# Differential attention's probabilities times values: three single-pass products of halves per key block in place of full-precision products per query block

## The edit

The products of probabilities and values are split as the weight units are. The probabilities transposed and v transposed are each kept as a high half (rounded to float32r by ACT's copy) and a low half (the difference, by DVE). For each key block a, one matmul takes all queries that see it: columns from 128a to 511, so widths of 512, 384, 256 and 128. There are three products for each key block, 12 matmuls in all.

The new semaphore order: `pt_done` is now counted by DVE when the low half of a block is written, so both the outputs and the transposes that reuse a PSUM bank wait for DVE's subtraction. The first two counts come from DVE (`start_dve`), and not from ACT. DVE's four subtractions of head g-1 stand behind `weights_lo(g, "q")` and ahead of `take(g, "k")`; for the last head they stand after its gate unit. The subtraction for v transposed (`v_tok_lo`) is the last thing in DVE's iteration of head g and now frees the bank `mixed`; `v_tok` has one slot and not two.

```diff
+class SplitTurns:
+    def __init__(self, c, ctx, att):
+        self.hi, self.lo = (sb(name, [P, NT, S], F32R) for name in ("pt_hi", "pt_lo"))
+    def start_dve(self, dve):
+        dve.sem_inc(self.att.pt_done, self.att.turns)
+    def block(self, halves, n):
+        return halves[:, 0:n + 1, n * P:(n + 1) * P]
+    def turned(self, n):
+        return self.att.turn[n % self.att.turns][:, 0:(n + 1) * P].rearrange("p (a q) -> p a q", q=P)
+    def take_hi(self, act, g):
+        act.wait_ge(self.att.outs, g + 1)
+        for n in range(NT):
+            act.wait_ge(self.att.turned, 2 * NT + g * NT + n + 1)
+            act.activation(self.block(self.hi, n), self.turned(n), ACT.Copy).then_inc(self.hi_done, 1)
+    def take_lo(self, dve, g, blocks):
+        for n in blocks:
+            dve.wait_ge(self.hi_done, g * NT + n + 1)
+            dve.tensor_tensor(self.block(self.lo, n), self.turned(n), self.block(self.hi, n).bitcast(F32),
+                              ALU.subtract).then_inc(self.att.pt_done, 1)
+    def outputs(self, pe, g, v_hi, v_lo):
+        pe.wait_ge(self.att.pt_done, self.att.turns + (g + 1) * NT)
+        pe.wait_ge(self.att.y_free, g + 1)
+        for a in range(NT):
+            to = self.att.out[0][:, a * P:]
+            pe.matmul(to, v_hi[:, a, :], self.hi[:, a, a * P:], start=a == 0, stop=False)
+            pe.matmul(to, v_hi[:, a, :], self.lo[:, a, a * P:], start=False, stop=False)
+            mm = pe.matmul(to, v_lo[:, a, :], self.hi[:, a, a * P:], start=False, stop=a == NT - 1)
+        mm.then_inc(self.att.outs, 1)
...
-    v_tok = sb("v_tok", [P, 2, NT, P])
+    v_hi, v_lo = (sb(name, [P, NT, P], F32R) for name in ("v_tok_hi", "v_tok_lo"))
...
         def outputs(g):
-            pe.wait_ge(v_done, g + 1)
-            att.outputs(pe, g, lambda kt, e: v_tok[:, g % 2, kt, :])
+            pe.wait_ge(mixed_free, 2 * g + 1)
+            pt.outputs(pe, g, v_hi, v_lo)
...
         def take_v_tok(g):
             act.wait_ge(v_turned, g + 1)
-            act.activation(v_tok[:, g % 2], mixed[:], ACT.Copy).then_inc(mixed_free, 1)
-            act.wait_ge(mixed_free, 2 * g + 1)
-            act.sem_inc(v_done, 1)
+            act.activation(v_hi[:], mixed[:], ACT.Copy).then_inc(v_hi_done, 1)
...
-                att.take_transposes(act, g - 1)
+                pt.take_hi(act, g - 1)
...
+        def v_tok_lo(g):
+            dve.wait_ge(v_hi_done, g + 1)
+            dve.tensor_tensor(v_lo[:], mixed[:].rearrange("p (n d) -> p n d", d=P), v_hi[:].bitcast(F32),
+                              ALU.subtract).then_inc(mixed_free, 1)
...
             take(g, "q", q[:, g % 2, :])
             if g > 0:
                 weights_lo(g, "q")
+            if g > 0:
+                pt.take_lo(dve, g - 1, range(NT))
             take(g, "k", k_[:, g % 2, :])
...
                 steps.steps_to_sums(dve)
             if g == H - 1:
                 take_gate(g)
+            v_tok_lo(g)
+        pt.take_lo(dve, H - 1, range(NT))
         normed_output(H - 1)
```

More of the change, by code:

```diff
@@ L1355, with __init__ @@
 class Attention:
-    def __init__(self, c, ctx, keys, maps, dv, scale, bias, turns=2, places=None, banks=None):
+    def __init__(self, c, ctx, keys, maps, dv, scale, bias, turns=2, places=None, banks=None, turned=True):
         sb, ps, sem = local(c, ctx)
@@ L1375, in __init__ @@
         if places is None:
-            places = ([[sb(f"s{par}_{m}", [P, at * P]) for m in range(maps)] for par in range(2)], sb("pt", [P, at, P]))
+            places = ([[sb(f"s{par}_{m}", [P, at * P]) for m in range(maps)] for par in range(2)], sb("pt", [P, at, P]) if turned else None)
         self.s, self.pt = places
@@ L1468, in outputs @@
             mm.then_inc(self.outs, 1)
+class SplitTurns:
+    def __init__(self, c, ctx, att):
+        sb, ps, sem = local(c, ctx)
+        self.c, self.att = c, att
+        self.hi, self.lo = (sb(name, [P, NT, S], F32R) for name in ("pt_hi", "pt_lo"))
+        self.hi_done, self.lo_done = sem("pt_hi"), sem("pt_lo")
+    def start_dve(self, dve):
[23 more added lines that the diff above has]
+        mm.then_inc(self.att.outs, 1)
 class GatedTiles:
@@ L1990, in branch_programs @@
     att = Attention(c, ctx, [(0, n + 1) for n in range(NT)], 2, 1, 64.0 ** -0.5,
-                    lambda n: mask[:, (NT - 1 - n) * P:], banks=banks)
+                    lambda n: mask[:, (NT - 1 - n) * P:], banks=banks, turned=False)
+    pt = SplitTurns(c, ctx, att)
     q, k_, v = sb("q", [P, 2, S]), sb("k", [P, 2, S]), sb("v", [P, 2, S])
-    v_tok = sb("v_tok", [P, 2, NT, P])
+    v_hi, v_lo = (sb(name, [P, NT, P], F32R) for name in ("v_tok_hi", "v_tok_lo"))
+    v_hi_done = sem("v_tok_hi")
     minus = sb("minus", [P, LINE])[:, 0:NT]
@@ L1998, in branch_programs @@
     gated, normed_done, h_hi_done, h_lo_done = sem("gated"), sem("normed"), sem("h_hi"), sem("h_lo")
-    v_turned, squared, total, rstd_done, y_done, hi_done, lo_done, chain, scaled, v_done = (
+    v_turned, squared, total, rstd_done, y_done, hi_done, lo_done, chain, scaled = (
         sem("v_turned"), sem("squared"), sem("total"), sem("rstd"), sem("y"), sem("y_hi"), sem("y_lo"),
-        sem("vector_chain"), sem("scaled"), sem("v_tok"))
+        sem("vector_chain"), sem("scaled"))
     normed = [att.s[0][m][:, n * S:(n + 1) * S] for m in range(2) for n in range(2)]
@@ L2160, in high @@
             act.activation(c.h_hi[:, k, :], normed[k % 4], ACT.Copy).then_inc(h_hi_done, 1)
-        att.start_act(act)
         for g in range(H):
@@ L2188, in scalar @@
                     weights_hi(n, "dt")
-        att.take_transposes(act, H - 1)
+        pt.take_hi(act, H - 1)
         square(H - 1)
@@ L2284, in vector @@
                 att.start_dve(dve)
+                pt.start_dve(dve)
                 lam.subtract(dve)
```

## What the kernel has to compute

```
p = softmax(q1 k1) - lam * softmax(q2 k2)          # per head, 512 x 512, causal
out = einsum('bhqk,bhke->bhqe', p.astype(vh.dtype), vh)   # all in float32
```

## Where the time went without the edit

| what | value |
|---|---|
| median of 3 runs | 2590.55 us (2590.28, 2590.55, 2590.93) |
| span of the profiled execution, first to last instruction | 2589.1 us |
| runs' times less that span | 1.2 to 1.8 us |
| mean granted clock of TensorE over the span | 0.998 |
| busy: PE, PEld, DVE, ACT | 99%, 82%, 54%, 45% |
| DMA | 252.14 MB, mean 97 GB/s |

### Profiler output for the unedited kernel

How to read it: one execution, slowest core, us unless ns; L and a number is a source line. 1 busy time by engine, 2 the same in 40 slices (tenths; PEclk the granted TensorE clock), 3 DMA queues, 4 the chain that set the end, 5 groups by cost and what they waited for, 6 DMA issues and landing times. The chain is left out here.

```text
span 2589.1 us, 35828 instructions
## 1 busy us (share of the span) xinstructions
PE 2560.2 (99%) x12682; PEld 2115.5 (82%) x12682; DVE 1398.5 (54%) x2481; ACT 1162.2 (45%) x2199; POOL 105.4 (4%) x85
## 2 busy tenths in 40 slices
PE   9999999999999999999999999999999999999997
PEld 7887778888888888888977778888788988888887
DVE  8555464444443344443755656787755645644425
ACT  6445554343332333333655545677643544533323
POOL 0000000010000100001000000111100101000001
PEclk9999999999999999999999999999999999999999
DMA  3222222222222322224422223333333423223234
GB/s 129 74 77 74 65 71 79 95 98 97 97 95 92 100 95 97 97 93 128 144 71 68 74 75 125 117 126 107 106 114 106 133 79 98 82 97 97 95 98 128
DMA packets 138937, 252.14 MB, mean 97 GB/s; under 512 B 15568, under 2 KB 26832, under 8 KB 138688
## 3 DMA queue, kind: packets, MB, share of 16 engines
q1 hardware_dynamic: 138816, 250.52, 30.1%
HBM read 248.30 MB, written 2.16 MB: 97 GB/s over the span
## 5 line engine op out<-in xcount | busy, mean ns | idle before, releaser
L172 ACT ACTIVATE w_hi<-w_raw 128x512 fp32r<-128x512 f32 (+2 forms) x890 | 505.9, 616 | 945.5 <-PE acc L219 938.7
L217 PE MATMUL acc<-h_hi,w_hi 128*128 128x512 f32 (+1 forms) x2184 | 871.7, 399 | 5.1 <-DVE w_lo L183 2.4
L219 PE MATMUL acc<-h_hi,w_lo 128*128 128x512 f32 (+1 forms) x2184 | 845.0, 387 | 0.0
L218 PE MATMUL acc<-h_lo,w_hi 128*128 128x512 f32 (+1 forms) x2168 | 837.5, 386 | 0.0
L183 DVE TENSOR_TENSOR w_lo<-w_raw,w_hi 128x512 fp32r<-128x512 f32 (+2 forms) x890 | 578.4, 691 | 402.5 <-ACT w_hi L172 399.0
L217 PEld LDWEIGHTS acc<-h_hi,w_hi 128*128 128x128 f32 x2184 | 410.3, 188 | 107.0 <-issue 22.5
L219 PEld LDWEIGHTS acc<-h_hi,w_lo 128*128 128x128 f32 x2184 | 410.1, 188 | 85.2
L218 PEld LDWEIGHTS acc<-h_lo,w_hi 128*128 128x128 f32 x2168 | 407.7, 188 | 81.7 <-issue 4.6
L217 PE MATMUL acc<-9_hid_hi,w_hi 128*128 128x512 f32 (+1 forms) x440 | 152.9, 347 | 0.0
L218 PE MATMUL acc<-9_hid_lo,w_hi 128*128 128x512 f32 (+1 forms) x440 | 152.5, 347 | 0.0
L219 PE MATMUL acc<-9_hid_hi,w_lo 128*128 128x512 f32 (+1 forms) x440 | 152.5, 347 | 0.0
(11 more groups left out here) (429 smaller groups left out, 3428.7 us busy)
## 6 DMA issues: line engine op xcount, KB each, us to landing
w_raw<-in_w_gu SPq DMA_DIRECT2D x264, 256.0 KB, 2.7
w_raw<-in_w_down SPq DMA_DIRECT2D x120, 256.0 KB, 2.7
w_raw<-in_w_ssd SPq DMA_DIRECT2D x80, 256.0 KB, 3.1
w_raw<-in_w_swa SPq DMA_DIRECT2D x56, 256.0 KB, 2.7
w_raw<-in_w_gla SPq DMA_DIRECT2D x48, 256.0 KB, 2.7
w_raw<-in_w_da SPq DMA_DIRECT2D x48, 256.0 KB, 2.7
w_raw<-in_w_ssd_out SPq DMA_DIRECT2D x48, 256.0 KB, 2.6
w_raw<-in_w_xa SPq DMA_DIRECT2D x48, 256.0 KB, 2.7
```

The costliest lines, as they stand in the source:

```text
L172: c.nc.scalar.activation(c.w_hi[:, k % 2, cols], c.raw[:, k % 2, cols], ACT.Copy).then_inc(c.hi_done, 1)
L217: pe.matmul(out, hi, x_hi[:, j, cols], start=first, stop=False)
L218: pe.matmul(out, hi, x_lo[:, j, cols], start=False, stop=False)
L219: return pe.matmul(out, lo, x_hi[:, j, cols], start=False, stop=final)
```

## On the chip

New time over old: 1.0017, so close to no change.

The changed kernel takes 2595.29 us, the median of 20 runs (2594.28 to 2596.31), against 2590.92 for the kernel before (20 runs, 2590.28 to 2591.93) on the same chip. The ratio is 1.0017, 95% interval 1.0011 to 1.0023: 4.4 us slower, within the 0.2% that I had called no change and in the range of 2589.0 to 2597.0, but 1.7 us above the 2593.6 forecast. Of these 1.7 us, 0.4 is the kernel before itself, which reads 2590.92 here against the 2590.55 of its first three runs; against the +3.0 us that I forecast for the change the miss is 1.4. The profiled span goes from 2589.1 to 2593.4 us.

What follows compares the result with a forecast made beforehand. PE, busy for 99% of the span, was taken to bound the kernel. Products -3.0, outputs' wait +1.8 and transposes' waits +4.2 sum to +3.0 us on the 2589.1 span; with 1.45 for the median, 2593.6 (range 2589.0 to 2597.0).

Steps and rivals of the forecast that it cites:

- The products: Each head's outputs: 12 single-pass products take 1.85 us in place of 2.23, a gain of 0.38, 3.0 us for 8 heads.
- the return to the unit's products: First unit step after a head's float32 products: 0.31 us and not 0.23, so 0.08 counted as part of their cost.
- The wait before the outputs: Heads 0 to 6: PE waits for DVE's last subtraction, 0.20 late plus 0.06 for a load; 1.8 us for seven.
- the -0.12 of an ordinary head: Predicted change, after less before, of a stretch with an ordinary head's outputs: -0.12 us.
- The wait before the transposes: PE waits for DVE's subtractions in heads 5, 6 and 7, losing 2.50, 0.86 and 0.88 us, together 4.2.
- My chain for head 7: DVE's order there: `v_tok_lo` to 1523.77, block 0 to 1523.98, block 1 to 1524.33; PE loses 0.88 us.
- the price of head 5's wait: Before head 5's second transposes: 2.50 us lost, with PE's clock taken at the full 2.4 GHz (1.00).
- What costs nothing: ACT's same copies with one wait and count fewer, v's single slot, `mixed`, DMA; about 2.3 us DVE time a head hidden.
- Rival 1: Outputs' narrow products no cheaper than float32 ones, stepping at 0.215: gain only 0.2 us, sum +5.8, 2596.4 us; chance 0.11.
- Rival 2: The transposes' waits don't reach PE, only the outputs' wait is left: -1.2, 2589.4 us; chance 0.13.
- Rival 3: The outputs' products cost by columns alone: gain 0.53 a head, 4.2 in all, sum +1.8, 2592.4 us; chance 0.06.

Runs made afterwards that it cites:

- all_three: The changed kernel with the edits of v_low_later, steps_moved and high_first together: 2587.69 us, ratio 0.9988 to the kernel before.
- high_first: The changed kernel with the outputs' eight products of high halves first, waiting for ACT alone, then the four with low halves: 2592.03 us.
- v_low_later: The changed kernel with DVE's subtraction for v transposed moved behind the subtractions of blocks 0 and 1 of the same head: 2592.74 us.
- steps_moved: The changed kernel with DVE's step sizes' work moved into its idle pieces, the reciprocal cut in two halves: 2590.69 us.
- filler_8: The changed kernel with eight extra, unused 512-column products on PE ahead of head 5's second group of transposes: 2594.68 us.
- pairs_of_blocks: The changed kernel with 30 products of 128 columns per head, three for each pair of blocks, in place of 12 of four widths: 2607.48 us.
- after_again: The changed kernel run again without any edit, in a later group: 2595.22 us, ratio 1.0017 to the kernel before.

## Looking back

### Why the prediction was right, and where it was off

- **The products: right.** Foretold 1.85 us; 1.94 measured, of which 0.08 is the first step behind the wait and belongs to the next point, so that 0.01 is the products' own. The widths step at 0.23, 0.17, 0.12 and 0.09, the narrow ones at 0.06, 0.11 and 0.11, against 0.23, 0.17, 0.12 and 0.10. I had let the 0.08 of the return to the unit's products go with the float32 products; 0.05 of it stayed. That the gain is real, all_three shows: with the waits gone an ordinary head's stretch is 0.33 us shorter than before, for the 0.38 foretold.
- **The wait before the outputs: right.** Late by 0.24 (0.20 foretold) plus the first step's 0.08 (0.06 foretold): 0.32 for 0.26. high_first takes exactly this away. These 0.06, the products' 0.01 and the return's 0.05 turn the -0.12 of an ordinary head into 0.00. In seven heads this is 0.8 us of the miss.
- **The wait before the transposes: right in place, and nearly in size.** Idle 2.31, 0.70 and 0.73 us; the starts were foretold 2.44 late in head 5 and are 2.47 late (1469.16 against the 1466.69 at which they were due). v_low_later and steps_moved show DVE's order as the cause. Heads 6 and 7 together come out 0.3 above the forecast, of which 0.1 is head 6's part of the 0.8 just named. My chain for head 7 has a slip: block 0's subtraction ends at 1523.77 + 0.29 = 1524.06 and not at 1523.98, so it should have read 0.96 and not 0.88; measured is 0.92 (1528.22 against the 1527.34 at which the transposes were due, and 0.04 in them).
- **The step that failed: the price of head 5's wait, which I set to its length.** I had read 1.00 for the clock in the stage and carried it through a change that makes PE idle. In the two profiles of the changed kernel the granted clock falls to 0.50 behind the wait; in the one compared here that costs 1.3 us beside the 2.47. filler_8, which keeps PE busy and leaves the wait as long, has neither. If it falls in a part of the executions only, some 0.6 us of the median is its share. That is an estimate from filler_8 against the changed kernel, whose ratios to the kernel before, 1.0015 and 1.0017, have intervals that overlap. With the 0.8 above the two account for the 1.4 between +3.0 and +4.4; what heads 6 and 7 add, the next point gives back.
- **What costs nothing: right, but one item gains.** "One wait and one count fewer" on ACT is 0.26 us at the dt units. There PE waits for a low half, which waits for ACT's rounding, and that stood behind ACT's wait for its own copy. ACT and PE before, then after:
```profile
1395.01 1.15 ACT L172 ACTIVATE w_hi<-w_raw 128x512 fp32r<-128x512 f32 x2 [0.17 <-ACT 13_v_tok L2130]
1396.52 0.47 PE L217 MATMUL acc<-h_hi,w_hi 128*128 128x512 f32 x1 [0.46 <-DVE w_lo L183]
```
```profile
1394.38 1.15 ACT L172 ACTIVATE w_hi<-w_raw 128x512 fp32r<-128x512 f32 x2
1395.87 0.47 PE L217 MATMUL acc<-h_hi,w_hi 128*128 128x512 f32 x1 [0.17 <-DVE w_lo L183]
```
  This link was read from the two traces and not tested by itself.
- **The rivals fell.** Rival 1 (narrow products as dear as float32 ones) by 0.11 against 0.215 in pairs_of_blocks; its time, 2596.4, is nearer to the measured one than my 2593.6, and by the time alone one could have taken it for true. Rival 2 (the transposes' waits don't reach PE) by the idle times. Rival 3 (columns alone) by the same 0.11 against 0.056.

That the time lies in the range is in part luck: the range was laid out for rivals 1 and 2, and the clock's share of the miss, which it was not made for, happened to fit in.

Open is how often the clock falls after a wait of 2.3 us, and what decides it in one execution.

### What to carry to other kernels

Where one engine is busy for 99%, cheaper work on it is paid in the same coin as a new wait: before work is moved to a "half idle" engine, lay its instructions end to end at the place where the bound engine will ask for them, and move what stands ahead (here the step sizes' work, worth 4.6 us) first. Let the products that need only the early half go first: here the late half's wait disappeared. When TensorE is the bound engine, count a wait of 2.3 us or more at more than its length, since the clock may fall behind it.

### What the runs showed of the hardware

- Granted clock after idle TensorE: still 1.00 after 0.5, 0.7 and 1.72 us; 0.50 after 2.31 or 2.32 us in three profiles of four (after, after_again and pairs_of_blocks, not high_first), and after 3.77 us. It cost 1.3 us for a wait of 2.3.
- A single-pass product of 128 columns with its own stationary operand steps at 0.112 us (pairs_of_blocks), one of 256 at 0.12, so below 256 columns the width saves next to nothing; in the series of four widths only the first narrow one stepped at 0.06.
- A product behind a wait adds 0.08 to its step; the step into the unit's work behind the float32r outputs adds 0.05, though no float32 product is near.
